# Hybrid decoder block on 8 cores: in the state prefix the norm is moved ahead of the gates, the LRU factors one tile later, the conv taps onto PSUM, the gated product onto GpSimd

**Profiler page.** How to read it: one execution, slowest core, us unless ns; L and a number is a source line. 1 busy time by engine, 2 the same in 40 slices (tenths; PEclk the granted TensorE clock), 3 DMA queues, 4 the chain that set the end, 5 groups by cost and what they waited for, 6 DMA issues and landing times.

```text
span 1069.0 us, 16466 instructions; the slowest of 8 cores (1063.3 to 1069.0 us)
## 1 busy us (share of the span) xinstructions
PE 1008.5 (94%) x5185; PEld 469.2 (44%) x5185; DVE 514.5 (48%) x770; ACT 497.2 (47%) x797; POOL 471.2 (44%) x482
## 2 busy tenths in 40 slices
PE   4898899699999999999999999999999999999996
PEld 1343334343444445444444454444444444444455
DVE  2879998953755324326564143355551432430024
ACT  2788885675445433334455342344553323143211
POOL 1333246465258744124388542052686330446400
PEclk9989999999999999999999999999999999999998
DMA  8899998887637765395566834773767456598632
GB/s 176 244 163 196 153 155 204 197 214 237 153 85 158 156 159 156 123 307 143 125 129 143 191 105 169 262 203 97 153 144 177 119 158 204 133 160 173 154 84 79
DMA packets 26403, 174.77 MB, mean 163 GB/s; under 512 B 2896, under 2 KB 5072, under 8 KB 6992
## 3 DMA queue, kind: packets, MB, share of 16 engines
q0 software_dynamic: 9456, 73.93, 40.8%
q1 hardware_dynamic: 16000, 93.50, 25.7%
q10 hardware_dynamic: 864, 6.29, 1.4%
HBM read 224.04 MB, written 27.26 MB: 235 GB/s over the span
## 4 chain that ended last, share of the span: by engine, by line
PE 76%; DVE 8%; issue 6%; ACT 4%; POOL 3%; DMA 2%; DVEq 0%; ACTq 0%; POOLq 0%; SPq 0%
PE psF L881 19%; PE psF L868 16%; PE psP L727 11%; PE psP L749 9%; PE psF L850 5%; PE psF L727 3%; PE psX L842 3%; PE psY L842 2%; DVE sb_R L1472 2%; PE psF L749 1%; ACT L931 1%; DVE sb_h L1422 1%; DVE sb_hid L1451 1%; PE psP L860 1%; PE psF L860 1%
## 5 line engine op out<-in xcount | busy, mean ns | idle before, releaser
L868 PE MATMUL psF<-sb_h,sb_wring 128*128 128x512 bf16 x1024 | 231.9, 379 | 2.9 <-ACT sb_rl L1196 2.6
L881 PE MATMUL psF<-sb_hid,sb_wring 128*128 128x512 bf16 x928 | 209.6, 379 | 0.0
L1931 POOL TENSOR_TENSOR sb_hid<-sb_rl 128x512 bf16<-128x512 f32 x128 | 137.7, 1078 | 127.9 <-ACT sb_rl L1196 127.7
L727 PE MATMUL psP<-sb_h,sb_wring 128*128 128x512 bf16 x608 | 151.0, 388 | 13.6 <-DVE sb_h L1422 9.4
L868 PEld LDWEIGHTS psF<-sb_h,sb_wring 128*128 128x128 bf16 x1024 | 99.7, 98 | 125.4 <-issue 6.4
L749 PE MATMUL psP<-sb_wring,sb_h 128*128 128x512 bf16 x592 | 139.8, 379 | 2.8 <-DVE sb_sgr L1536 1.7
L1196 ACT ACTIVATE sb_rl<-psF 128x512 f32<-128x512 f32 x128 | 75.9, 596 | 141.2 <-PE psF L868 112.4
L881 PEld LDWEIGHTS psF<-sb_hid,sb_wring 128*128 128x128 bf16 x928 | 88.3, 98 | 98.6
L727 PEld LDWEIGHTS psP<-sb_h,sb_wring 128*128 128x128 bf16 x608 | 59.6, 99 | 94.0 <-issue 30.0
L749 PEld LDWEIGHTS psP<-sb_wring,sb_h 128*128 128x128 bf16 x592 | 57.1, 98 | 71.8 <-issue 5.4
L1422 DVE SCALAR_TENSOR_TENSOR sb_h<-sb_x,sb_ca,sb_rstd 128x512 bf16<-128x512 f32 x88 | 62.9, 769 | 25.0 <-ACT sb_rstd L1000 25.0
(11 more groups left out here) (211 smaller groups left out, 1427.1 us busy)
## 6 DMA issues: line engine op xcount, KB each, us to landing
sb_wring<-scr SPq DMA_DIRECT2D x62, 1024.0 KB, 6.6
sb_wring<-wblk POOLq DMA_DIRECT2D x57, 1024.0 KB, 10.5
sb_x<-xt SPq DMA_DIRECT2D x10, 1024.0 KB, 12.9
scr<-sb_wring SPq DMA_DIRECT2D x10, 1024.0 KB, 23.1
scr<-wblk POOLq DMA_DIRECT2D x8, 1024.0 KB, 23.6
outT<-sb_x ACTq DMA_DIRECT2D x6, 1024.0 KB, 6.8
sb_x<-xt POOLq DMA_DIRECT2D x2, 1280.0 KB, 8.8
sb_x<-xt SPq DMA_DIRECT2D x4, 512.0 KB, 7.8
```

Of the source, the lines that this page charges most:

```text
L727: ins = pe.matmul(out, lhsT=w3[:, c, cols], rhs=h1(st)[:, c, :], start=(c == 0), stop=(c == 7))
L868: ins = pe.matmul(out, lhsT=w3[:, c, (u % 4) * 128:(u % 4 + 1) * 128], rhs=H[1][:, c, :], start=(c == 0), stop=(c == 7))
L881: ins = pe.matmul(out, lhsT=w3[:, f, :], rhs=hid[:, f, :], start=(f == 0), stop=(f == 31))
L1931: p.tensor_tensor(out=hid[:, u, :], in0=rl[u % 2], in1=rl[u % 2], op=ALU.mult).then_inc(sems["p_hid"], 1)
```

**Timings so far.**

| what | us |
|---|---|
| three timed runs | 1069.21, 1133.59, 1195.49 (median 1133.59) |
| profiled execution, its own time | 1070.75 |
| its span, slowest core (cores 1063.3 to 1069.0) | 1069.0 |
| TensorE busy in the span | 1008.5 (94%) |
| VectorE, ScalarE, GpSimd busy | 514.5, 497.2, 471.2 |
| mean granted TensorE clock, by core | 0.986 to 0.990 |

**Task.**

```python
h  = rmsnorm(x, norm1_g)                       # x: (4, 4096, 1024) float32
xa, ga, q, k, v, gr, sa, sb = split(h @ w_in)
xa = causal_depthwise_conv4(xa, conv_w) + conv_b
# RG-LRU, per channel block
r = sigmoid(xa @ w_r + b_r); i = sigmoid(xa @ w_i + b_i)
log_a = -8 * r * softplus(-lam); a = exp(log_a)
u = sqrt(-expm1(2 * log_a)) * (i * xa)
h_lru[t] = a[t] * h_lru[t-1] + u[t]
ya = gelu(ga) * h_lru
yb = silu(gr) * head_rmsnorm(retention(rope(q), rope(k), v))
m  = sigmoid(sa) * (ya @ w_a) + sigmoid(sb) * (yb @ w_b)
x  = x + m @ w_out
x  = x + relu(rmsnorm(x) @ w1)**2 @ w2
out = rmsnorm(x)
```

**Modification.** Order of work in a prefix tile. ScalarE: the last tile's factor stands behind each tap, then all squares, the norm of the next tile, the gates, the decays; in tile 0 the decays stand ahead of the squares. TensorE: the eight sums of squares stand behind xa and beside the first k and v, ahead of all gate matmuls. VectorE: half of the next h is made after the scans, the rest one k later; the gated products are gone.

Conv taps of the prefix read xa straight from PSUM, two channel groups in turn; ScalarE copies out only the last three columns of xa, and GpSimd adds the tile edge (nine products a channel group, summed) before its cast. The gates of the prefix use the sigmoid table instead of tanh, so the gated product is a plain product, and GpSimd makes it. The ring of squares has four places instead of three. The last prefix tile issues one scratch cast instead of two; the other stands behind the load of gr's block in the first main tile.

```diff
-PREFIX_CASTS = (1, 2, 3, 2)
+SQ = 4
+PREFIX_CASTS = (1, 2, 3, 1)
@@ pe_walk
     for st in range(1, NST):
-        do("xa", st, 0)
-        do("xa", st, 1)
-        do("xa", st, 2)
-        stats("n1", st + 1, 0)
-        do("xa", st, 3)
-        stats("n1", st + 1, 1)
+        for j in range(4):
+            do("xa", st, j)
         do("kvp", st - 1, 0)
         do("k", st, 0)
-        stats("n1", st + 1, 2, 3)
+        stats("n1", st + 1, 0, 1, 2)
+        do("v", st, 0)
+        stats("n1", st + 1, 3, 4, 5, 6, 7)
+        do("k", st, 1)
         do("gate", st, 0)
-        do("v", st, 0)
-        do("k", st, 1)
-        stats("n1", st + 1, 4, 5)
+        do("v", st, 1)
         do("gate", st, 1)
-        do("v", st, 1)
-        stats("n1", st + 1, 6, 7)
+        do("k", st, 2)
         do("gate", st, 2)
-        do("k", st, 2)
+        do("v", st, 2)
         do("gate", st, 3)
-        do("v", st, 2)
         do("k", st, 3)
         do("v", st, 3)
@@ bank release of xa's PSUM
         if nm == "xa":
-            return "a_xa" if st > NST else "a_tap", n + 1
+            return ("d_cv", conv_done(n)) if st < NST else ("a_tap" if st == NST else "a_xa", n + 1)
@@ ScalarE, xa
-                a.copy(out=xa_ext[j][:, 3:T + 3], in_=psum(("xa", st, j))).then_inc(sems["a_xa"], 1)
+                if st >= NST:
+                    a.copy(out=xa_ext[j][:, 3:T + 3], in_=psum(("xa", st, j))).then_inc(sems["a_xa"], 1)
+                else:
+                    if st >= 2:
+                        q.wait_ge("p_eg", 3 * (st - 1))
+                    last3 = xa_ext[j][:, 0:3] if st == NST - 1 else halo[:, st % 2, j, 0:3]
+                    a.copy(out=last3, in_=psum(("xa", st, j))[:, T - 3:T]).then_inc(sems["a_xa"], 1)
@@ ScalarE, gates
-                tables(EXP, GELU)
+                if st < NST:
+                    tables(SIGM)
+                else:
+                    tables(EXP, GELU)
@@ ScalarE, prefix
                     for j in range(4):
                         gates(0, j)
+                    tables(LN)
+                    for j in range(4):
+                        decays(0, j)
                     for c in range(8):
                         square("n1", 1, c)
+                    norm("n1", nx)
                 else:
-                    xa(st, 0)
-                    xa(st, 1)
-                    square("n1", nx, 0)
-                    xa(st, 2)
-                    square("n1", nx, 1)
-                    xa(st, 3)
-                    square("n1", nx, 2)
-                    square("n1", nx, 3)
-                    gates(st, 0)
-                    square("n1", nx, 4)
-                    square("n1", nx, 5)
-                    gates(st, 1)
-                    square("n1", nx, 6)
-                    square("n1", nx, 7)
-                    gates(st, 2)
-                    gates(st, 3)
-                norm("n1", nx)
-                for j in range(4):
-                    decays(st, j)
-                for j in range(4):
-                    factor(st, j)
+                    for j in range(4):
+                        xa(st, j)
+                        factor(st - 1, j)
+                    for c in range(8):
+                        square("n1", nx, c)
+                    norm("n1", nx)
+                    for j in range(4):
+                        gates(st, j)
+                    for j in range(4):
+                        decays(st, j)

             def first_main(st):
                 for j in range(4):
                     xa(st, j)
+                    factor(st - 1, j)
@@ VectorE
+            def tap(st, j, i):
+                k, xc = 2 - i, xc4[j]
+                if i:
+                    q.wait_ge("d_cv", tap_no[st, j, i - 1] + 1)
+                else:
+                    q.wait_ge("a_tap", 4 * st + j + 1)
+                v.scalar_tensor_tensor(out=xc[:, 3 - k:T], in0=psum(("xa", st, j))[:, 0:T - 3 + k],
+                                       scalar=convw[:, j, k:k + 1], in1=xc[:, 3 - k:T], op0=ALU.mult,
+                                       op1=ALU.add).then_inc(sems["d_cv"], 1)
             def prefix(st):
-                for j in range(4):
-                    conv(st, j)
+                for j in (0, 2):
+                    for i in range(3):
+                        tap(st, j, i)
+                        tap(st, j + 1, i)
                 if st == 0:
                     for t in range(4):
                         rope("k", 0, t)
-                    for j in range(4):
-                        gated(0, j)
                     for t in range(4):
                         value_decayed(0, t)
                     for c in range(8):
                         apply_h("n1", 1, c)
                 else:
-                    for t in range(2):
-                        rope("k", st, t)
-                        value_decayed(st, t)
+                    rope("k", st, 0)
+                    value_decayed(st, 0)
                     for j in range(4):
                         scan(st - 1, j)
                     for j in range(4):
                         carry(st - 1, j)
+                    rope("k", st, 1)
+                    value_decayed(st, 1)
+                    for c in range(4):
+                        apply_h("n1", st + 1, c)
                     rope("k", st, 2)
                     value_decayed(st, 2)
-                    for c in range(8):
+                    for c in range(4, 8):
                         apply_h("n1", st + 1, c)
-                    for j in range(4):
-                        gated(st, j)
                     rope("k", st, 3)
                     value_decayed(st, 3)
@@ GpSimd
+            def edges(st):
+                p.tensor_tensor(out=edge_p, in0=shifted_halo((st - 1) % 2),
+                                in1=convw[:, :, 0:3].unsqueeze(2).broadcast_to([128, 4, 3, 3]),
+                                op=ALU.mult).then_inc(sems["p_eg"], 1)
+                p.tensor_tensor(out=edge, in0=edge_p[:, :, :, 0], in1=edge_p[:, :, :, 1],
+                                op=ALU.add).then_inc(sems["p_eg"], 1)
+                p.tensor_tensor(out=edge, in0=edge, in1=edge_p[:, :, :, 2], op=ALU.add).then_inc(sems["p_eg"], 1)
@@ conv_bf16
+                if 0 < st < NST:
+                    p.tensor_tensor(out=xc4[j][:, 0:3], in0=xc4[j][:, 0:3], in1=edge[:, j, :],
+                                    op=ALU.add).then_inc(sems["p_ea"], 1)
+            def gated(st, j):
+                L3 = lru3(st, j)
+                q.wait_ge("a_ti", 4 * st + j + 1)
+                p.tensor_tensor(out=L3, in0=L3, in1=xc4[j], op=ALU.mult).then_inc(sems["p_u"], 1)
             def prefix(st):
+                if st > 0:
+                    edges(st)
                 for j in range(4):
+                    if st > 0:
+                        gated_in(st - 1, j)
                     conv_bf16(st, j)
-                if st > 0:
-                    for j in range(4):
-                        gated_in(st - 1, j)
+                for j in range(4):
+                    gated(st, j)
@@ first_main
                 load_blocks(walk_pos["xa", st, 3])
+                cast(1)
```

More of the change, by code:

```diff
@@ L263, in build_nc @@
     rstd = [sb(f"rstd{i}", [128, T]) for i in range(2)]
-    sqb = sb("sqb", [128, 3, T], BF16)
+    sqb = sb("sqb", [128, SQ, T], BF16)
     wring = sb("wring", [128, 5, 4096], BF16)
@@ L278, in build_nc @@
     xa_ext = [sb(f"xa_ext{j}", [128, T + 3]) for j in range(4)]
+    halo = sb("halo", [128, 2, 4, 5])
     rl = [sb(f"rl{i}", [128, T]) for i in range(2)]
@@ L285, in build_nc @@
     Rb = R.bitcast(BF16)
+    edge_p = R[:, 0:36].rearrange("p (a b c) -> p a b c", a=4, b=3)
+    edge = R[:, 36:48].rearrange("p (a b) -> p a b", a=4)
     def deep(i):
@@ L351, in build_nc @@
     wibd = sb("wibd", [128, 512], BF16)
-    small = sb("small", [128, 24])
+    small = sb("small", [128, 25])
     nsp, n4sp, n8sp = small[:, 0:4], small[:, 4:8], small[:, 8:12]
@@ L355, in build_nc @@
     sixt, epsc, onec, lnq = small[:, 20:21], small[:, 21:22], small[:, 22:23], small[:, 23:24]
+    fourth = small[:, 24:25]
     PB = [nc.alloc_psum_tensor(f"psP{i}", [128, 512], F32).ap() for i in range(2)]
@@ L571, in build_nc, with shifted_halo, gated_done @@
     CAST_REST = [10, 11, 12, 13, 23, 25, 27, 29]
-    def conv_done(n):
-        return 3 * (n + 1) if n < 4 * NST + 4 else 12 * NST + 12 + 4 * (n - 4 * NST - 3)
+    tap_no = {}
+    for st in range(NALL):
+        if st < NST:
+            for j in (0, 2):
+                for t in range(3):
+                    for jj in (j, j + 1):
+                        tap_no[st, jj, t] = len(tap_no)
+        else:
+            for j in range(4):
+                for t in range(3 if st == NST else 4):
+                    tap_no[st, j, t] = len(tap_no)
+    def conv_done(n):
+        return tap_no[n // 4, n % 4, 2 if n < 4 * NST + 4 else 3] + 1
+    def shifted_halo(par):
+        h = halo[:, par]
```

(78 more changed lines are left out.)

6 lines of the change are left out of this document (4 added, 2 removed).

**Forecast.** It took the prefix as bound not by TensorE but by its wait for the normalised tile, whose norm stands behind the gates. 9 - 1.5 - 1 = 6.5, plus 1 us of clock, made 7.5 us: 1062 us, range 1052 to 1071.

**Effect.** About level: a run takes 0.18% more time than it did.

Over 20 timed runs of each, the kernel before has a median of 1069.85 us and the changed kernel 1071.92 us. The ratio is 1.0018, 95% interval [1.0011, 1.0024]: slower by about 1.9 us. The single undisturbed times of the kernel before lie between 1068.8 and 1070.0 us, those of the changed kernel between 1069.1 and 1074.6 us.

The account below looks back on a forecast made before the run.

Parts of the forecast that it names:

- banks held by the taps: Prefix: taps that read PSUM hold its banks longer, a loss of about 1 us in all.
- the term for tile 0: Tile 0: decays and table load before the squares delay the norm about 5.5 us; taps near 62, 1.5 us lost.
- The gain in tiles 1 to 3: Prefix tiles after the first: period from 32.7 to near 29.5 us, 3 us less in each of three, 9 us.
- the norm ahead of the gates: Prefix tiles: norm gets ahead of all gates, so the next tile's projection no longer stops TensorE; part of the 9 us.
- VectorE's relief of 2.7 us a tile: Prefix: gated products, 4 x 0.687 us a tile, go to GpSimd; VectorE falls from 31 to about 28 us.
- The clock term: Prefix: some 1 us of clock regained, counted as a gain.
- shift as a whole: Behind the factors between the first main tile's taps: work is bound by TensorE and shifts as a whole; no separate size.
- The forecast's other side: First main tile: table loads and later factors make scans late; 7.5 us given back plus tile 0's 5 us stall, 1074 us.

**Why the prediction was wrong.**

It forecast 1062 us, 7.5 us faster, by a sum of four terms: 9 us from shorter tiles 1 to 3, less 1.5 us for tile 0, less 1 us for banks held by the taps, plus 1 us of clock. Measured were 1071.92 against 1069.85 us, ratio 1.0018, which also lies 0.9 us above the range given.

**Main cause: the term for tile 0 was 1.5 us and measured 7.0 us.** The prediction saw that the decays ahead of the squares would stop TensorE at its first statistics matmul. It put the norm about 5.5 us later, and let ScalarE hide 4 us of that, because before the change ScalarE reached the next taps late anyway (at 60.62 us on core 7). The step that failed is the size of the delay. On core 3 the norm's last step went from 48.93 to 59.45 us, 10.5 us later, and the first tap of tile 1 from 59.45 to 66.53 us. So ScalarE's old lateness hid 3.4 us, close to what was assumed; the delay was nearly twice as long. Once ScalarE had finished the norm it had nothing left to do and idled 6.32 us until TensorE's first xa was there.

The 10.5 us have three parts. A table load and the decays stand between the last gate and the first square, 42.98 to 49.93 us: 6.95 us, where 5.5 had been counted. The gates themselves ended 2.78 us later, which the prediction had at nothing: TensorE had stopped 2.17 us for a PSUM bank that the taps held, and its next eight matmuls began at 31.34 us and took 3.08 us, where before they began at 30.25 and took 1.89. And from the first square to the norm's last step it took 9.52 instead of 8.73 us: TensorE stopped for 5.42 us, and ran the next eight matmuls in 3.62 instead of 1.89 us at the lower clock.

The first tap of tile 1 came 39.8 instead of 32.9 us behind that of tile 0. With the norm of tile 0 alone put back ahead of the decays it came 31.7 us behind, and the kernel took 1066.34 us, ratio to before 0.9959 [0.9943, 0.9975]; with the decays alone moved ahead in the kernel before, 36.8 us behind, and 1074.86 us, ratio 1.0043 [1.0027, 1.0059]. So this order costs 4.6 us in the kernel before and 6.3 us in the changed one.

**The gain in tiles 1 to 3 was 9 us in the forecast and measured 6.0 us, and a part of its reason was wrong.** Tiles took 31.7, 30.1 and 30.5 us instead of about 32.8; 29.5 had been forecast. With the norm of tile 0 put back they took 30.6, 30.1 and 30.5 us, so 1.1 us of what is missing is tile 0's stall again. The forecast had read VectorE's share of a tile off one stretch of 20 us, where it is 0.95, and so 31 us of 32.7; over the whole tile on core 7, from 60.62 to 93.29 us, it is 29.7. Right was that the norm ahead of the gates pays: put back behind them, those tiles took 33.9, 33.5 and 34.5 us and the kernel 1092.14 us. Wrong was that VectorE's relief of 2.7 us a tile pays. With the gated product back on VectorE the tiles took 31.7, 30.4 and 30.5 us and the kernel 1072.75 us, ratio 1.0023 [1.0012, 1.0034], which can't be told from the changed kernel. One reason is that GpSimd beside it slows VectorE's normalised h from 743 to 868 ns. By the Trainium skill, page "SBUF — State Buffer", section "Who interferes with whom", a VectorE instruction with two SBUF inputs contends with a GpSimd instruction that reads SBUF, and one with at most one SBUF input, outside its two-port modes, does not. The trace agrees: h reads two SBUF tensors and stretches; the second and third taps, which read one input from PSUM, took 736 to 738 ns, and the same taps from an SBUF copy 994 to 1082 ns. The other reason is that VectorE had slack: in the changed kernel a table load of 1.28 us and a factor stand between ScalarE's first and second tap, and VectorE waits 6.0 us in two tiles for those taps. What sets the 30 us is open: VectorE is busy 27.18 of a tile's 30.07 us, ScalarE 26.99 and TensorE 26.88.

**The banks held by the taps, 1 us in the forecast, made TensorE wait 2.0 us in tiles 1 to 3 and 2.2 us in tile 0; what that costs at the end was not separated.** With the taps on an SBUF copy and the bank freed early, tile 0 took 39.0 instead of 39.8 us, but tiles 1 to 3 took 34.2, 34.0 and 33.9 us and the kernel 1088.18 us. That run also gives ScalarE four copies a tile, so it shows that this way round is worse, and not how much of it is the slower taps.

**The clock term had the wrong sign.** From the first tap of tile 0 to the main tiles the mean granted clock on core 3 was 0.95 before and 0.94 after; with the norm of tile 0 put back it was 0.97. In tiles 1 to 3 alone it rose from 0.97 to 0.98, but in tile 0 it fell from 0.90 to 0.82. From 45 to 70 us it was 0.86 before, 0.73 after and 0.93 with the norm put back.

**What follows didn't shift as a whole.** When the main tiles started 9.2 us earlier than in the changed kernel, counted from the first tap, only 6.3 us reached the end: on core 3 the first main tile took 110.2 instead of 107.7 us, and one core stopped 2.2 us for a weight block from the scratch. With the moved scratch cast also put back in the prefix it took 107.4 us, no core stopped, and the kernel took 1062.43 us, ratio 0.9929 [0.9915, 0.9944]. That this is the forecast's figure is luck in part: there tile 0 is 1.2 us shorter than before and tiles 1 to 3 together 7.2 us, where the forecast had 1.5 us longer and 9 us shorter. With the cast alone put back it was 1.0007 [0.9998, 1.0017] and two cores stopped. So the cast's place matters when the main tiles start early; what it does otherwise is open, and so is where the changed kernel's last microsecond behind the prefix comes from. Its profiled execution shows no stop for a block, while its single times spread over 5.5 us. Late blocks are the likely cause, not a shown one: with the gated product back on VectorE and no other work moved, the profiled execution took 1074.57 us, and its slowest core stopped 3.2 us for a block and lost 6.2 us by it.

The forecast's other side, the 5 us stall of tile 0 with the gain given back (1074 us), named the right stall but put the loss of the gain in the scans of the first main tile. The gain was not lost there: up to the output projection that tile took 107.7 us in both kernels, averaged over the cores. The gain was made in tiles 1 to 3, and offset before they began.

**What to carry to other kernels.**

When an order of work is changed for all rounds of a loop, cost the first round by itself: there another engine's in-order queue may stand on exactly what was moved back, and the work that filled the wait in the old order may be the work that was moved. Before counting relief of one engine as time won, find which engine is waited for at the end of the round, and whether the engine that takes the work over slows the one that gave it up. And a transfer that is free while the code behind it is late can be on the path once that code starts earlier, so test it together with the gain.

**What the runs showed of the hardware that was not expected.**

A VectorE multiply-add on 128x509 f32 took 736 ns with one input in PSUM and 1082 ns with both in SBUF, GpSimd working beside it; in the kernel before, with GpSimd less busy (11.8 of a tile's 32.8 us against 22.0 of 34.0), the SBUF form took 811 ns at 128x512. A single stop of 5.42 us was followed by a TensorE block at the lower clock: eight matmuls took 3.62 us, and 3.02 us in another kernel, instead of 1.89. A stop of 3.25 us for a weight block in a main tile, with the low clock behind it, made its stretch 6.2 us longer. In the trace ScalarE's switch of tables cost its load only: one load starts at 42.98 us, takes 1.28 us, and the next activation starts at 44.27.
